# Normalized tokens by turning hT back, and the final norm vector spread out of two rows

**Profiler page.** How to read it: one execution, slowest core, us unless ns; L and a number is a source line. 1 busy time by engine, 2 the same in 40 slices (tenths; PEclk the granted TensorE clock), 3 DMA queues, 4 the chain that set the end, 5 groups by cost and what they waited for, 6 DMA issues and landing times.

```text
span 287.3 us, 2723 instructions; the slowest of 8 cores (285.6 to 287.3 us)
## 1 busy us (share of the span) xinstructions
PE 189.8 (66%) x939; PEld 92.9 (32%) x939; DVE 176.6 (61%) x467; ACT 56.3 (20%) x121; POOL 95.4 (33%) x92
## 2 busy tenths in 40 slices
PE   7999999999960850755075451634566545299993
PEld 7996778867440510211011110100111001022321
DVE  4792988113793059889997479854454446445642
ACT  3453616301201162102200022000000000000032
POOL 2061692000376011387047432272224430470000
PEclk9999999999997765699579955697555775969997
DMA  7999999999999999999999999999999999999971
GB/s 161 308 326 349 326 350 335 344 347 330 342 295 329 331 340 343 334 334 345 322 345 345 346 332 323 351 331 338 348 339 340 326 341 337 317 349 339 309 265 39
DMA packets 14557, 92.26 MB, mean 321 GB/s; under 512 B 1744, under 2 KB 2128, under 8 KB 4432
## 3 DMA queue, kind: packets, MB, share of 16 engines
q0 software_dynamic: 9792, 67.11, 69.4%
q1 hardware_dynamic: 4608, 24.86, 26.2%
q10 hardware_dynamic: 144, 0.13, 0.1%
HBM read 91.83 MB, written 0.26 MB: 321 GB/s over the span
## 4 chain that ended last, share of the span: by engine, by line
DMA 39%; PE 31%; DVE 14%; another core or an unknown queue 4%; issue 4%; ACT 3%; POOL 3%; POOLq 0%; SPq 0%; DVEq 0%
DMA rows<-experts,idx 28%; DMA rows<-experts,half_idx 8%; DVE rows L1075 6%; PE ps L596 5%; PE ps L872 5%; PE ps L754 3%; PE ps L714 3%; POOL rows L451 3%; DMA kx<-keys_x 2%; PE ps L647 2%; DVE diag L1090 2%; PE ps L649 2%; PE ps L648 2%; PE ps L687 1%
## 5 line engine op out<-in xcount | busy, mean ns | idle before, releaser
L872 PE MATMUL ps<-rows,diag 128*64 128x512 f32 x256 | 84.7, 792 | 80.0 <-DVE diag L1090 79.6
L443 POOL DMA_INDIRECT rows<-experts,idx x60 | 66.1, 1101 | 125.6 <-PE ps L872 86.2
L1075 DVE CUSTOM_DVE_ANT_0 rows<-rows,hf 128x1024 f32<-128x1024 f32 x64 | 77.3, 1223 | 43.1 <-DMA rows<-experts,idx 43.1
L872 PEld LDWEIGHTS ps<-rows,diag 128*64 128x64 f32 x256 | 18.6, 166 | 144.3 <-DVE diag L1090 113.4
L569 ACT ACTIVATE a_gelu<-a_dot,stat 128x2 f32<-128x2 f32 (+1 forms) x34 | 10.0, 295 | 139.2 <-DVE a_dot L1075 139.2
L1090 DVE TENSOR_SCALAR diag<-fold,a_gelu,gates 128x64 f32<-128x64 f32 x64 | 17.9, 352 | 14.3 <-ACT a_gelu L569 11.5
L863 PE MATMUL ps<-x,ident 128*128 128x512 f32 x32 | 17.5, 675 | 0.0
L451 POOL DMA_INDIRECT rows<-experts,half_idx x8 | 9.2, 1150 | 12.8 <-PE ps L872 10.7
L920 DVE TENSOR_TENSOR w_lo<-w_raw,w_hi 128x512 fp32r<-128x512 f32 x8 | 8.2, 1080 | 5.1 <-ACT w_hi L473 5.1
L647 PE MATMUL ps<-w_hi,x_hi 128*128 128x512 f32 x24 | 9.9, 414 | 0.0
L863 PEld LDWEIGHTS ps<-x,ident 128*128 128x128 f32 x32 | 5.9, 206 | 11.7 <-issue 11.7
(11 more groups left out here) (179 smaller groups left out, 255.5 us busy)
## 6 DMA issues: line engine op xcount, KB each, us to landing
w_raw<-w_units SPq DMA_DIRECT2D x14, 1024.0 KB, 21.3
w_more<-w_units SPq DMA_DIRECT2D x4, 1024.0 KB, 18.1
kx<-keys_x SPq DMA_DIRECT2D x2, 904.0 KB, 12.1
kx<-keys_x SPq DMA_DIRECT2D x3, 452.0 KB, 7.3
skT<-sub_keysT SPq DMA_DIRECT2D x1, 1024.0 KB, 21.2
rows<-experts,idx POOLq DMA_INDIRECT x60, 26.9
kx<-keys_x SPq DMA_DIRECT2D x1, 256.0 KB, 3.2
wpl<-w_pool SPq DMA_DIRECT2D x1, 256.0 KB, 27.7
```

What stands on the lines that cost most here:

```text
L443: pool.indirect_dma_start(rows[:, j % BUFS], None, experts, bass.IndirectOffsetOnAxis(ap=idx[:, j // TOPK, j % TOPK:j % TOPK + 1], axis=0) ...
L872: last = pe.matmul(ps[c * OWN:(c + 1) * OWN, 0], diag[:, g % DIAGS, i], rows[:, j % BUFS, D + c * W:D + (c + 1) * W], start=False, stop=j ...
L1075: dve.tensor_tensor_reduce(u, u, hf[:], 1.0, 0.0, ALU.mult, ALU.add, a_dot[:, j:j + 1]).then_inc(dots_done, 1)
```

**Old kernel.**

| | before |
|---|---|
| Time, median of 3 runs | 291.06 us (290.0 to 298.24) |
| Profiled execution, its own time | 289.0 us |
| Its span, slowest core (core 2) | 287.3 us |
| Spans of all cores | 285.6 to 287.3 us |
| Mean granted TensorE clock, die 0 and die 1 | 0.815 and 0.768 |
| PE busy | 189.8 us (66%) |
| DVE busy | 176.6 us (61%) |
| POOL busy | 95.4 us (33%) |
| ACT busy | 56.3 us (20%) |
| Gather queue (67.11 MB), share of 16 DMA engines | 69.4% |
| Weight queue (24.86 MB), share of 16 DMA engines | 26.2% |

**Computes.**

```python
def rmsnorm(x, g):
    y = x * lax.rsqrt(jnp.mean(x * x, axis=-1, keepdims=True) + EPS)
    return y * g

x  = x + mixers(rmsnorm(x, norm_mix)) @ w_out
hf = rmsnorm(x, norm_ffn)
# peer(hf): 8 heads, 16 experts each
q    = hf @ w_query
sc   = einsum('bshpc,hpkc->bshpk', q, sub_keys)
best = top 16 of the sums of the two halves' top 16
a    = einsum('chkd,cd->chk', expert_u[idx], hf)
y    = einsum('chk,chkd->cd', gelu(a) * softmax(best), expert_v[idx])
out  = rmsnorm(x + y, norm_final)
```

**Change tried.** The normalized tokens are no longer made of o2, a gain tile and a fold matrix, but by multiplying the blocks of hT with the identity, once for each half of the partitions. The load of the gain tile and VectorE's product go. The final norm vector, of which a full 128x512 tile was loaded, comes as two rows with two rows of ones and zeros beside them; TensorE spreads them over the partitions, and ScalarE copies them out of PSUM.

```diff
+        fin_rows, o = at("fin_rows", [2, W + P], F32, o)
...
-                    sp.dma_start(hf[:, 0:W], gain_ffn).then_inc(g_ffn_in, 16)
...
-            sp.wait_ge(o2_done, 2)
-            sp.dma_start(g_fin[:], gain_fin).then_inc(g_fin_in, 16)
+            sp.dma_start(fin_rows[:], gain_rows).then_inc(fin_rows_in, 16)
...
             for n in range(1, SLOTS):
                 query_out(n)
                 query_folded_out(n)
+            act.wait_ge(g_fin_spread, 1)
+            act.activation(g_fin[:], ps[:, QPT_BANK], ACT.Copy).then_inc(g_fin_out, 1)
...
             def tokens(c):
-                half = slice(c * OWN, (c + 1) * OWN)
-                pe.wait_ge(o2g_done, 1)
-                pe.matmul(ps[:, c], fold[half], hf[half, W:], start=True, stop=True).then_inc(fold_done, 1)
+                for k4 in range(KU):
+                    for b in (0, OWN):
+                        last = pe.matmul(ps[b:b + OWN, c, k4 * P:(k4 + 1) * P], hT[:, c * KU + k4], ident[:],
+                                         start=True, stop=True)
+                last.then_inc(fold_done, 1)
...
             key_scores(3)
+            pe.wait_ge(fin_rows_in, 16)
+            pe.matmul(ps[:, QPT_BANK], fin_rows[:, W:], fin_rows[:, 0:W], start=True, stop=True).then_inc(g_fin_spread, 1)
...
-            dve.wait_ge(o2_done, 2)
-            dve.wait_ge(g_ffn_in, 16)
-            dve.tensor_tensor(hf[:, W:], o2[:], hf[:, 0:W], ALU.mult).then_inc(o2g_done, 1)
...
-            dve.wait_ge(g_fin_in, 16)
+            dve.wait_ge(g_fin_out, 1)
             dve.wait_ge(ssq3_done, 1)
             dve.tensor_tensor(x2[:], ps[:, 0], g_fin[:], ALU.mult)
...
-        "gain_ffn": f(np.repeat(g_ffn.reshape(2, W), OWN, axis=0)),
-        "gain_fin": f(np.repeat(g_fin.reshape(2, W), OWN, axis=0)),
+        "gain_rows": f(np.concatenate([g_fin.reshape(2, W), np.repeat(np.eye(2, dtype=np.float32), OWN, axis=1)], axis=1)),
```

More of the change, by code:

```diff
@@ L81, with block_program @@
 FIRST = [sum(GROUPS[:g]) for g in range(len(GROUPS))]
-def block_program(nc, keys_x, x_res, w_units, w_pool, sub_keysT, experts, gain_ffn, gain_fin, att_consts, out):
+def block_program(nc, keys_x, x_res, w_units, w_pool, sub_keysT, experts, gain_rows, att_consts, out):
     ctx = ExitStack()
@@ L222, in block_program @@
         res_in = sem("res_in")
-        g_ffn_in = sem("g_ffn_in")
-        g_fin_in = sem("g_fin_in")
+        fin_rows_in = sem("fin_rows_in")
+        g_fin_spread = sem("g_fin_spread")
+        g_fin_out = sem("g_fin_out")
         w_in = [sem(f"w_in{r}") for r in range(RING + EXTRA)]
@@ L280, in block_program @@
         ssq2_done = sem("ssq2_done")
-        o2g_done = sem("o2g_done")
         rstd2_done = sem("rstd2_done")
@@ L1199 @@
     nc = bacc.Bacc("TRN2", target_bir_lowering=False, num_devices=1)
-    names = ["keys_x", "x_res", "w_units", "w_pool", "sub_keysT", "experts", "gain_ffn", "gain_fin", "att_consts"]
+    names = ["keys_x", "x_res", "w_units", "w_pool", "sub_keysT", "experts", "gain_rows", "att_consts"]
     aps = [nc.dram_tensor(n, in_maps[0][n].shape, U8 if n == "att_consts" else F32, kind="ExternalInput").ap() for n in names]
```

**Outcome.** The kernel now needs 0.81% more time.

The changed kernel is slower by 0.8%: a median of 292.7 us (23 runs, 290.75 to 300.5) against 290.54 us for the kernel before (23 runs, 288.67 to 302.99). The ratio is 1.0081, 95% interval 1.0063 to 1.01, or +2.4 us where the sum on record had -1.6 us. The highest times of both are runs in which one die was disturbed, and every ratio in this document leaves such runs out. The profiled execution has spans of 284.9 to 289.5 us by core.

The account below looks back on a forecast made before the run. The prediction took the kernel to be bound by its transfers nearly end to end. From 291.06 us it took 1.6 us for removed loads, counting added PE work and ScalarE delay as hidden: 289.5 us, range 287.4 to 291.8 us.

Parts of the forecast that it names:

- the sum on record: Whole kernel: 291.06 us less 1.6 us for removed loads, with everything else counted as zero, gives 289.5 us.
- The turning of hT: On PE, 16 matmuls of 128 columns replace two of 512: 0.8 us more, swallowed by the wait behind them.
- a wait of 12.13 us: PE standing from 79.55 us for query weights still under way; claimed to swallow the 0.8 us added on PE.
- The delay of ScalarE: Spread behind the last key scores: 0.7 us scores, 1.05 us matmul, 0.6 us copy; Exp table load about 2.3 us later.
- the delay counts zero: From 104 to 144 us DVE works on landed rows and gathers in flight cover the 2.3 us; counted as zero.
- A wait of 19.32 us: Wait for DMA following DVE's unbroken work from 104 to 144 us; given as the reason the delay is covered.
- all of the 1.6 us of removed transfers count: 0.52 MB less at 321 to 340 GB/s, from a queue never empty around the query weights: minus 1.6 us.
- The way named for a slower result: Delay at 100 us reaches row buffer release, gather queue thins, 2.3 us stay: 291.8 us; slower by over 2%: 0.03.

**Why the prediction was wrong.**

The forecast was 1.6 us faster; the kernel is 2.4 us slower. The main cause is ScalarE's copy of the spread norm vector, with the wait for TensorE's spread, ahead of the first Exp: the first row buffers come free later, and the queue of gathers runs empty at 122 us. The same delay put by itself into the kernel before, with no load taken out, gave +2.1 us (ratio 1.0071, 95% interval 1.0044 to 1.0098). Point by point:

- What the parts cost. The turning of hT was put at 1.9 us, 0.8 us more than before, hidden by a wait of 12.13 us behind it. It measured 1.90 us, and the change to the tokens alone, with the norm vector loaded as before, came to a ratio of 1.0001. Right in size, but the wait was misread as TensorE standing for query weights still under way. The last 8 KB packet of the weights landed at 78.9 us on core 2, and TensorE's query matmuls of the third slot were done at 84.1 us; it is ScalarE's copy of their result that comes only at 91.70 us. On core 4 of the same execution the same matmuls end at 84.05 us and the copy follows at 84.07 us, with no such wait. The delay of ScalarE was put at 2.3 us and measured 2.4 us (1.37 us from query copy to table load before, 3.78 us after). Right.
- That the delay counts zero, because "the gathers in flight cover such a delay". This step failed, and it carries the result. A wait of 19.32 us for a gather, from 148 us on, was taken as proof of a full queue at 122 us. But a long wait for a transfer says that the work on the rows had caught up with the transfers by 148 us, not how much was queued before. There are 12 row buffers; two more gathers go out when the first two are free, and between 108 and 119 us none comes free, since VectorE makes 9 us of picks there. So 14 gathers of 1.05 MB must last. On core 2 of the kernel before the trace's packet records have 14.45 MB of gathers landed by 122 us, of 14.68 MB issued before the 15th gather, so 0.23 MB or 0.7 us of work was left; on core 1 it was 0.10 MB, 0.3 us. The 15th gather is issued at 118.7 us on core 2 and at 119.9 us on core 1, and the first packet of the first gather comes 2.3 us behind the start of its issue (74.47 to 76.81 us on core 2; 1.9 to 2.5 us on the eight cores). By an estimate from these numbers the next gather began with a margin of 1.7 us on core 2 and 0.1 us on core 1, and core 1 moves only 274 GB/s from 122 to 126 us already then. After the change the 15th, issued at 121.97 us on core 2, would by the same 2.3 us start at 124.3 us, 1.4 us after the queue ran out (0.29 MB were left at 122 us). The rate from 122 to 126 us is 160 GB/s instead of 326, and over the 12 us from 122 us on 0.86 MB less are moved, 2.5 us of transfers. With ScalarE held back by 3.9 us instead of 2.4 us the loss was +4.4 us (ratio 1.0149, 1.0088 to 1.021). With the copy left where it is but the second slot's picks one group of rows later, so that two more gathers are queued, the kernel took 0.9999 times the kernel before (0.9976 to 1.0022).
- That all of the 1.6 us of removed transfers count. This step failed as well. With the copy moved behind the 21st Gelu the kernel takes 1.0009 times the kernel before (0.9972 to 1.0046), and the full saving would be 0.9945; a saving of half of it, 0.8 us, is not excluded. The busy share of the DMA engines was read as one queue from end to end. There are two, and the second one, the gathers, starts when the first expert number is known, at 74.47 us on core 2 before and 74.49 us after, which no load was holding up. The weights were through about 1 us earlier on core 2, the rate from 74 to 78 us fell from 338 to 237 GB/s, and by 90 us both kernels had landed the same gathers (3.66 MB before, 3.58 MB after on core 2, by the packet records). This is read from the trace; no run started the gathers earlier.
- The way named for a slower result was that the 2.3 us pass to the release of the row buffers and the gather queue runs thin. That is the right mechanism with the wrong size, 291.8 us, because it still took the 1.6 us off.

The Trainium skill, DMA: Bandwidth & Descriptors, section Latency and other measured facts, puts the first byte of a transfer issued by GpSimd at about 1 us. This trace agrees when it is counted from the end of the issue: 74.47 us and 1.15 us of issue give 75.62 us, and the first packet comes at 76.81 us, 1.2 us later (0.7 to 1.4 us on the eight cores of the kernel before).

Two things stay open. The rate from 82 to 90 us falls with the change as well (from 296 and 328 to 266 and 287 GB/s on core 2) although the engines count as busy at 0.95 and 0.96; why the packets are slower there was not tried. And the cores of one die come later to the Exp table load than those of the other (99.2 to 101.5 us against 90.9 to 91.6 us in the kernel before), which is why they alone are at the edge: ScalarE stands in front of the third slot's query copy although TensorE's matmuls for it end at 84 us. The profile names no releaser, and nothing was run on it.

**What to carry to other kernels.**

A DMA share near 1 is no proof that removed bytes are worth their transfer time: look where the next stream of transfers starts and by what. Before something is put ahead of a producer, count what is queued when the longest pause between two releases begins, and compare it with the pause; a long wait later in the chain doesn't say it. Work that is needed only at the end, such as a copy of the final norm vector, belongs behind the first results, not ahead of them: moved there, the loss was gone (1.0009 instead of 1.0081).

**What the runs showed of the hardware.**

- Full engines, fewer bytes. On core 2 of the changed kernel the DMA share is 0.95 at 266 GB/s from 82 to 86 us, and 1.02 at 344 GB/s from 78 to 82 us, with gathers alone under way in both. Busy share alone doesn't tell a good stretch from a slow one; the GB/s column does.
- One die is late. In the kernel before, the Exp table load starts at 99.2 to 101.5 us on cores 0 to 3 and at 90.9 to 91.6 us on cores 4 to 7; in all profiles of the experiments cores 4 to 7 are the late ones (102 to 108 us against 91 to 97 us, one core at 99.1 us). With ScalarE held back by 2.4 us in the kernel before, the early cores took no longer (0.3 to 1.2 us less) and the late ones took 0.8 to 2.3 us more, and the time is that of the slowest core.
- A copy needs no table of its own. Moved between the Gelus it took 0.58 us, and the number of table loads stayed at 4 for each of the lines that need one. The Trainium skill, ScalarE: Activation LUTs, section Table sets: the hidden batching unit, says that cheap functions such as copy are in every set; the trace agrees.
